# Chunk maps and recurrence steps of RWKV-7 as 64x64 matmuls with alternating row halves

### Which function is being tuned?

```python
def step(S, inp):                      # RWKV-7, one token, 16 heads of 64x64 state
    r_t, w_t, k_t, v_t, kk_t, a_t = inp
    s_kk = jnp.einsum('bhij,bhj->bhi', S, -kk_t)
    S = (S * w_t[:, :, None, :]
         + s_kk[..., :, None] * (kk_t * a_t)[:, :, None, :]
         + v_t[..., :, None] * k_t[:, :, None, :])
    return S, jnp.einsum('bhij,bhj->bhi', S, r_t)

A = sink_window_attention(q, k, v, sinks, rel_bias)          # own chunk only
B = rwkv7_time_mix(...)                                      # scan of step over 512 tokens
mix = (sigmoid(gA) * (A @ WbA) + sigmoid(gB) * (B @ WbB)) @ W_out
x = x + rms_norm(mix, post_mix_g)
ff = square(relu(rms_norm(x, pre_ffn_g) @ w_ff_up)) @ w_ff_down
return x + rms_norm(ff, post_ffn_g)
```

### Which lines change?

Three things. (1) A map product with 128 output rows becomes two with 64 output rows, and the order alternates the two halves of the contraction rows. (2) A step's product over 128 rows becomes two over 64 rows that add up in the same PSUM place: the state part and the value part. The value part of the next chunk stands between the state parts of this one. States and values have tiles of their own; the first chunk has no state part, so the zero state goes. A step now uses two banks, and VectorE scales by halves of the heads on 128 partitions instead of by row halves on 64. (3) The last two transposes of values (6 and 7) move ahead of the last map product; VectorE copies half of those values before it adds the last map's addend.

```diff
+    V = [at_kib(f"V{C}", [2, KC, CH], k) for C, k in enumerate((102, 110, 114, 34))]
+    St = at_kib("St", [KC, CH], 184)
...
             for s_ in range(8):
-                for o in range(2):
-                    r = mm(bank(o)[:, CH * s_:CH * s_ + CH], RA[C][side(o), 8 * hh + s_, :], XB[n % 2][side(o), s_, :],
-                           start=True, stop=True)
+                for g in range(2):
+                    for o in range(2):
+                        r = mm(bank(o)[side(g), CH * s_:CH * s_ + CH], RA[C][side(o), 8 * hh + s_, CH * g:CH * g + CH],
+                               XB[n % 2][side(o), s_, :], start=True, stop=True)
             r.then_inc(S("mg_mm"), 1)
...
-                    if 4 <= n < 7:
+                    if n >= 4:
                         values_to_tokens(2 * (n - 4))
                     panel_mm(ready[0])
+                    if n == 7:
+                        values_to_tokens(7)
                     maps(n)
                     if 4 <= n < 7:
                         values_to_tokens(2 * (n - 4) + 1)
...
+        def value_part(c, m, e):
+
+            return mm(bank(2 * (c % 2) + m // 4)[side(e), CH * m:CH * m + CH], chunk_map(c, e, m, side(1 - e)),
+                      V[c // 2][side(1 - e), c % 2, m, :], start=(m % 4 == 0), stop=False, skip_group_check=True)
+
+        def state_part(c, m, e):
+
+            return mm(bank(2 * (c % 2) + m // 4)[side(e), CH * m:CH * m + CH], chunk_map(c, e, m, side(e)),
+                      St[side(e), m, :], start=False, stop=True, skip_group_check=True)
+
+        pe.wait_ge(S("xb_ev"), 8)
+        for g in range(2):
+            pe.wait_ge(S(("v_even", "v_odd")[g]), 4)
+            for m in range(4 * g, 4 * g + 4):
+                for e in range(2):
+                    value_part(1, m, e)
         pe.wait_ge(S("map_ev"), 8)
...
+        for g in range(2):
+            for m in range(4 * g, 4 * g + 4):
+                for e in range(2):
+                    r = value_part(0, m, e)
+            r.then_inc(S("s_mm"), 1)
+        for c in range(1, NCH):
+            for g in range(2):
+                pe.wait_ge(S("st"), 2 * (c - 1) + g + 1)
+                for m in range(4 * g, 4 * g + 4):
+                    if c + 1 < NCH:
+                        value_part(c + 1, m, 0)
+                    state_part(c, m, 0)
+                    r = state_part(c, m, 1)
+                    if c + 1 < NCH:
+                        r = value_part(c + 1, m, 1)
+                r.then_inc(S("s_mm" if c + 1 < NCH else "y_mm"), 1)
...
         for c in range(NCH - 1):
-            for e in range(2):
-                dve.wait_ge(S("s_mm"), 2 * c + e + 1)
-                TT(SV[(c + 1) % 6][side(e), e], v8(bank(c % 2))[side(e)], wc[side(e), :, c:c + 1].to_broadcast([64, KC, HD]), M_) \
+            for g in range(2):
+                ms_ = slice(4 * g, 4 * g + 4)
+                dve.wait_ge(S("s_mm"), 2 * c + g + 1)
+                TT(St[:, ms_, :], v8(bank(2 * (c % 2) + g))[:, ms_, :], wc[:, ms_, c:c + 1].to_broadcast([P, 4, HD]), M_) \
                     .then_inc(S("st"), 1)
```

More of the change, by code:

```diff
@@ L152, in build @@
     addend = [at_kib(f"addend{i}", [2, 8, CH], k) for i, k in enumerate((184, 106))]
-    SV = [at_kib(f"SV{i}", [2, KC, CH], k) for i, k in enumerate((102, 110, 114, 18, 22, 34))]
+    V = [at_kib(f"V{C}", [2, KC, CH], k) for C, k in enumerate((102, 110, 114, 34))]
+    St = at_kib("St", [KC, CH], 184)
     XS = at_kib("XS", [2, NBLK, BLK, BLK], 106)
@@ L241, in hcol, with chunk_map @@
         return 8 * hh + 4 * e + mm
-    def chunk_map(c, e, m):
-        return RA[c // 2][:, 8 * (m // 4) + 2 * (m % 4) + e, CH * (c % 2):CH * (c % 2) + CH]
+    def chunk_map(c, e, m, rows):
+        return RA[c // 2][rows, 8 * (m // 4) + 2 * (m % 4) + e, CH * (c % 2):CH * (c % 2) + CH]
     def side(e):
@@ L502, in _ @@
                     apart(nc.gpsimd.tensor_copy(by_side(b, o, e)[side(e)], eye[side(e)]))
-        pool.wait_ge(S("lv_mm"), 20)
-        for e in range(2):
-            apart(ms(SV[0][side(e), e].rearrange("p a b -> p (a b)"), 0.0))
         pool.wait_ge(S("rb_ev"), 4)
@@ L901, in _ @@
                 turn(ytmp[1], 5, four)
[L903 to L908, removed]
-        pe.wait_ge(S("map_ev"), 8)
[L911 to L927, removed]
+        def value_part(c, m, e):
[4 more added lines that the diff above has]
+                      St[side(e), m, :], start=False, stop=True, skip_group_check=True)
@@ L1214, in values_out @@
             if C == 3:
-                act.wait_ge(S("s_mm"), 4)
-            if C == 2:
                 act.wait_ge(S("xb_mm"), 6)
@@ L1220, in values_out @@
                 for e in range(2):
-                    r = A(SV[(2 * C + o) % 6][side(1 - e), e, 4 * g:4 * g + 4, :], by_head[side(o), :, e, :], ACT.Copy)
+                    r = A(V[C][side(1 - e), o, 4 * g:4 * g + 4, :], by_head[side(o), :, e, :], ACT.Copy)
             r.then_inc(S(v), 1)
@@ L1251, in _ @@
             attention(u)
-        for n in (6, 7):
-            values_out(n)
         act.wait_ge(S("turned"), 6)
@@ L1529, in _, with maps_out @@
                     n = 4 * pair + 2 * s + hh
[L1530 to L1539, removed]
+                    def maps_out():
+                        dve.wait_ge(S("mg_mm"), n + 1)
+                        dve.wait_ge(S("kt_ev"), n + 1)
+                        after(dve, "aside", 8 + 4 * (n - 5) if n >= 6 else 0)
+                        for o in range(2):
+                            r = TT(RA[C][:, 8 * hh:8 * hh + 8, CH * o:CH * o + CH], v8(bank(o)), addend[n % 2][:, o], A_)
+                        r.then_inc(S("map_ev"), 1)
+                    if n < 7:
+                        maps_out()
+                    if n >= 4:
+                        v, by_head = n - 4, bank(7).rearrange("p (m e j) -> p m e j", m=4, e=2)
+                        dve.wait_ge(S("v_mm"), 2 * v + 2)
+                        if v == 3:
                             dve.wait_ge(S("xb_mm"), 6)
@@ L1542, in _ @@
                             for e in range(2):
-                                r = nc.vector.tensor_copy(SV[2 * V + o][side(1 - e), e, 4:8, :], by_head[side(o), :, e, :])
+                                r = nc.vector.tensor_copy(V[v][side(1 - e), o, 4:8, :], by_head[side(o), :, e, :])
                         r.then_inc(S("v_odd"), 1)
+                    if n == 7:
+                        maps_out()
                     if n == 5:
@@ L1598, in _ @@
             dve.wait_ge(S("y_mm"), i + 1)
-            y_i = half(v8(bank(1 + 2 * i)), i)
+            y_i = half(v8(bank(2 + i)), i)
             nc.vector.tensor_reduce(stat(0, i), y_i, AX, A_).then_inc(S("gn"), 1)
```

### What does the profiler show before the change?

How to read it: one execution, slowest core, us unless ns; L and a number is a source line. 1 busy time by engine, 2 the same in 40 slices (tenths; PEclk the granted TensorE clock), 3 DMA queues, 4 the chain that set the end, 5 groups by cost and what they waited for, 6 DMA issues and landing times.

```text
span 417.8 us, 8577 instructions; the slowest of 8 cores (410.6 to 417.8 us)
## 1 busy us (share of the span) xinstructions
PE 360.3 (86%) x3692; PEld 226.3 (54%) x3692; DVE 201.3 (48%) x321; ACT 165.0 (39%) x284; POOL 44.2 (11%) x102
## 2 busy tenths in 40 slices
PE   0799999999997959977899999998977989996564
PEld 0675777686773644414876697666963323331121
DVE  1876798646685649986821254156563120000001
ACT  2877888956553375035255301743211011110000
POOL 7101111211010001315310000021000000000000
PEclk9999999999999899999999999999896989999999
DMA  7967532115504804799058640364999999999991
GB/s 184 257 194 158 99 99 103 60 42 138 190 1 108 249 11 122 231 288 304 16 144 294 210 155 3 108 200 137 291 333 306 314 322 326 331 343 322 311 338 49
DMA packets 25493, 80.34 MB, mean 192 GB/s; under 512 B 2096, under 2 KB 6352, under 8 KB 25456
## 3 DMA queue, kind: packets, MB, share of 16 engines
q1 hardware_dynamic: 22880, 77.24, 59.5%
q10 hardware_dynamic: 2576, 2.56, 3.0%
HBM read 78.74 MB, written 1.05 MB: 191 GB/s over the span
## 4 chain that ended last, share of the span: by engine, by line
PE 65%; DMA 17%; DVE 9%; ACT 6%; issue 2%; ACTq 0%; DVEq 0%
PE PS L563 18%; PE PS L520 17%; DMA panel<-w_down 10%; PE PS L718 7%; DMA ring<-w_in 4%; PE PS L907 4%; PE PS L827 4%; DMA raw<-w_slab 3%; PE PS L817 2%; PE PS L635 1%; PE PS L569 1%; DVE sqs L1342 1%; DVE r1l L1312 1%; PE PS L791 1%; PE PS L838 1%
## 5 line engine op out<-in xcount | busy, mean ns | idle before, releaser
L520 PE MATMUL PS<-r1h,whi 128*128 128x512 f32 x136 | 55.9, 411 | 13.4 <-DVE wlo L1330 12.7
L520 PE MATMUL PS<-r1h,wlo 128*128 128x512 f32 x136 | 53.7, 395 | 0.0
L520 PE MATMUL PS<-r1l,whi 128*128 128x512 f32 x136 | 53.7, 395 | 0.0
L563 PE MATMUL PS<-panel,f 128*64 128x512 f32 x128 | 30.5, 600 | 12.5 <-DMA panel<-w_down 12.5
L520 PEld LDWEIGHTS PS<-r1h,whi 128*128 128x128 f32 x136 | 25.9, 191 | 28.3 <-DVE wlo L1330 12.7
L563 PE MATMUL PS<-ring,hown 128*64 128x512 f32 (+1 forms) x116 | 36.3, 608 | 5.2 <-DMA ring<-w_in 4.5
L1656 DVE TENSOR_TENSOR scaled<-PS,row_b 128x512 f32<-128x512 f32 x1 | 0.7, 692 | 71.7 <-ACT sqo L1269 71.7
L563 PE MATMUL PS<-panel,hf 128*64 128x512 f32 x128 | 29.8, 618 | 0.0
L520 PEld LDWEIGHTS PS<-r1h,wlo 128*128 128x128 f32 x136 | 25.9, 191 | 5.8
L520 PEld LDWEIGHTS PS<-r1l,whi 128*128 128x128 f32 x136 | 26.0, 191 | 5.2 <-issue 0.2
L563 PEld LDWEIGHTS PS<-panel,f 128*64 128x64 f32 x128 | 9.1, 136 | 33.0 <-issue 33.0
(11 more groups left out here) (249 smaller groups left out, 618.1 us busy)
## 6 DMA issues: line engine op xcount, KB each, us to landing
panel<-w_up SPq DMA_DIRECT2D x16, 1024.0 KB, 17.7
panel<-w_down SPq DMA_DIRECT2D x16, 1024.0 KB, 23.1
ring<-w_in SPq DMA_DIRECT2D x29, 512.0 KB, 5.8
raw<-w_slab SPq DMA_DIRECT2D x16, 512.0 KB, 4.1
panel<-w_br SPq DMA_DIRECT2D x4, 1024.0 KB, 9.3
ring<-w_br SPq DMA_DIRECT2D x8, 512.0 KB, 4.0
panel<-w_out SPq DMA_DIRECT2D x4, 1024.0 KB, 8.5
xs<-xT SPq DMA_DIRECT2D x4, 512.0 KB, 11.5
```

The source lines that it names most:

```text
L520: r = mm(bank(bank_), w[n % 3][:, kc, :], x[:, kc, :], start=(kc == 0 and k == 0), stop=(kc == KC - 1 and k == 2))
L563: r = mm(out_, lhs(k0 + i), w, start=start, stop=stop)
```

### How fast was the old version?

| | |
|---|---|
| time, median of 3 runs | 418.73 us (417.82 to 420.24) |
| profiled execution, its own time | 419.49 us |
| span of its slowest core, shown below | 417.8 us (cores 410.6 to 417.8) |
| mean granted clock of that core | 0.977 |
| TensorE busy | 360.3 us (86%) |
| VectorE busy | 201.3 us (48%) |
| ScalarE busy | 165.0 us (39%) |
| moved by DMA | 80.34 MB |
| chain that ended last | TensorE 65%, DMA 17%, VectorE 9%, ScalarE 6% |

### Faster or slower?

Run time went up by 0.75%.

| | before | after |
|---|---|---|
| median of 20 runs | 419.02 us | 422.03 us |
| ratio, 95% interval | | 1.0075 (1.0056 to 1.0093) |
| profiled execution, its own time | 419.49 us | 424.14 us |
| span of its slowest core | 417.8 us (core 4) | 422.4 us (core 7) |
| spans of the eight cores | 410.6 to 417.8 | 407.7 to 422.4 |

The kernel became 0.75% slower where 1.6% faster was forecast.

The account below looks back on a forecast made before the run. TensorE was taken to bound the kernel up to about 291 us, then the weight transfers. Transfers starting 5.6 us sooner plus about 1 us from panels 8 and 9 gave 6.6 us less, 412.1 us, 8 in 10 between 409.0 and 418.5.

Parts of the forecast that it names:

- Map products on four quarters of the array overlap: Map product batches: all four quarters run at once, about 34 ns a product, 1.1 us a batch instead of 1.93.
- The weight transfers start 5.6 us sooner: Start of the panel queue: eight map batches save 6.6 us, two moved transposes cost 1.0, so it comes 5.6 us sooner.
- A step falls from 1.87 to about 1.2 us: Recurrence: each step falls from 1.87 to about 1.2 us, y some 12 instead of 20 us behind the last map.
- What the steps gain is mostly lost: Recurrence steps: their gain is TensorE time ahead of a DMA wait, so mostly lost; no size of its own.
- y frees its five rooms before the queue needs them: Transfer queue: earlier y frees five rooms in time, panels 8 and 9 no longer wait until 296.99 us; about 1 us.
- The strongest way to the other side: Map products: quarters sharing columns, or weight loads, don't overlap; start 1 to 2 us later, about 420.0; slower by over 0.5%: 0.09.

### Why was the prediction wrong?

**Main cause.** The new recurrence uses up instructions faster than they arrive while the DMA engines carry weights. TensorE stands still three times, each time at a border of 256 instructions, 9.9 us in all on the slowest core (7.4 to 10.0 over the eight), and waits for nothing else. Each pause ends 1.0 to 1.6 us after a 16 KB packet of the queue of instructions has landed. The same kernel with the weight transfers held back until y stood 1.8 us instead of 9.0 on core 4: there the packets mostly start 0.7 to 1.3 us after the border instead of 2.3 to 5.6 us, and take 0.9 to 1.4 us in both. The recurrence became 5.5 us longer (25.0 instead of 19.5 us from the start of the weight transfers to the recurrence's output y, mean of cores 4 to 7). Its last output frees the places in memory (rooms) of five weight panels of 1 MB, and the DMA engines, which set the end, stood nearly still for 3.8 to 5.0 us around it on every core, which they did on none before.

**Map products on four quarters of the array overlap: right.** The forecast halved the 67 ns of products that alternate between two quarters on a diagonal, to 34 ns a product and 1.1 us a batch. A batch, 16 products before and 32 now, took 1.09 us instead of 1.93. The Trainium skill, "TensorEngine Tiling (Array Packing)", section "Available Configurations", lists 64x64 as four tiles. The trace agrees: 32 such products took 1.09 us.

**The weight transfers start 5.6 us sooner (6.6 us from eight batches of map products, less 1.0 for two moved transposes): the size was off.** Measured, from the first product of the triangular solve to the start of the transfers, on cores 4 to 7: 2.2 us less (94.2 instead of 96.4 us). The first four batches gave 3.4 us. The stretch from the fourth to the fifth then grew by 3.3 us (34.7 instead of 31.4). Of these 2.1 are pauses by "issue", the long one behind the fourth batch at a border of 256 instructions too; behind it the granted clock was 0.70 from 236 to 241 us on core 4, where before it was 1.00. The last four gave 2.1 us net of the transposes. With the map products alone changed the stretch was also 94.2 us, and the whole from the triangular solve to the end 3.7 to 4.0 us shorter; cores 4 to 7 spanned 2.7 to 3.0 us less. So the smaller gain alone would have left the kernel faster.

**A step falls from 1.87 to about 1.2 us, so y comes some 12 us after the last map product instead of 20: this step failed.** y came 25.8 to 27.0 us after the start of the last batch of map products on cores 4 to 7, where it had been 20.7 to 22.3. The forecast set no cost for bringing the instructions in. The pace of the work itself was nearly as forecast: the first block of 256 instructions of the new steps, two steps, was used up in 2.6 us (295.41 to 298.02 us, core 7), 1.3 us a step. But a step had become 128 instructions (64 MATMULs and 64 loads) where it had been 64. The kernel before used a block in four steps, 7.75 us (299.57 to 307.32 us, core 4), and its next packet had landed 1.9 us ahead of the border: the old step was just slow enough to be fed. The new one uses a block in 2.6 us, and with weights moving the next was there 5.9 to 7.9 us after the last one had begun, the first two times on each of the eight cores. Products over all 128 rows with alternating column halves, which need half the instructions, had no such pause, and y came 16.3 us after the start of the transfers.

The Trainium skill, "Runtime: NRT & Kernel Launch", section "Instruction fetch mechanics", has instructions refilled over a DMA queue in blocks of 16 KiB, 256 instructions, and calls the cost "mostly hidden". The trace agrees on the block, with 256 instructions between pauses and 16 KB a packet. It differs on the cost: 9.9 us of pauses on the slowest core.

**What the steps gain is mostly lost, as TensorE time ahead of a DMA wait, and y frees its five rooms before the queue needs them, with panels 8 and 9 sent sooner, about 1 us more: wrong in sign.** Panels 8 and 9 did go out at once. A gain of the steps is lost in part: with the column halves alternating y came 2.4 us sooner than with the map products alone changed, and the sum of the stages was 1.0 to 1.3 us less. A loss isn't. y frees the rooms of panels 11 to 15, and the queue before it holds only five panels and own x, 5.5 MB. At 300 GB/s (the DMA rate from 291 to 306.5 us, core 4 of the kernel after) that is 18 us, so by this estimate y may come up to some 18 us behind the start of the transfers without being seen. Before it came at 19.5 us, with the DMA engines 0.95 busy; at 25 us it showed.

**The strongest way to the other side named the wrong rival.** It had quarters that don't overlap, and 420.0 us. They do overlap, so that this lies nearer to the 422.03 us measured is chance. With the steps and the transposes alone changed, and the old map products, the stretch from the triangular solve to the end grew by 4.4 to 5.2 us.

**The lower clock follows the pauses rather than causes the loss.** 0.94 instead of 0.98 over the span, 0.55 behind a pause. Without weight traffic the recurrence of the same kernel ran at 1.00; with the map products alone changed cores 4 to 7 had 0.964 to 0.979. Behind the first two pauses the low clock cost nothing on core 7: a block was used up in 3.3 and 3.6 us instead of 2.6, and TensorE then stood until the next one was there. What the lower clock adds elsewhere wasn't measured apart.

**Open.** The median grew by 3.0 us, the stretch from the first product of the triangular solve to the end by 1.2 on cores 4 to 7 and by 0.7 over all eight. That product itself started 1.0 us later (mean of the eight cores, 193.2 and 194.2 us), ahead of all changed work. In the kernel with the weights held back, which is the same up to there, it started at 193.1 us, so this is more likely a difference between executions. It was not followed why the stretch behind y is 2.1 us shorter in the kernel after. That the packet of instructions starts late because weights are moving is shown by holding them back. That it stands in line behind packets of weights on its DMA engine is inferred.

### What carries over to other kernels?

Count instructions, not only products: where products are cut smaller so that they overlap, TensorE may ask for blocks of 256 instructions faster than the queue brings them, above all while weights fill the DMA engines. Here a block came every 7.0 to 7.6 us in the middle of such a stretch. Look for "issue" waits spaced by a fixed number of instructions, and for the packets of the queue of instructions just ahead of their ends. What helped here were wider products that overlap as well (column halves over all 128 rows: 16.3 us against 25.0); work with few instructions in between may help too, which no run shows. Before writing off a stage as hidden behind transfers, find what its last output releases, and how much longer it may take before the transfers run dry.

### What did the runs show of the hardware?

- Instructions of TensorE come in blocks of 256, one 16 KB packet each. With the DMA engines 0.9 to 1.0 busy with weights the packet that ends a pause started up to 5.6 us after the border of the block, and the next border was crossed 5.9 to 7.9 us after the last. With them 0.02 busy it mostly started 0.7 to 1.3 us after the border, and a block took 3.1 to 3.5 us on core 4, pauses included. The packet itself took 0.9 to 1.4 us in both, and TensorE went on 1.0 to 1.6 us after it had landed.
- Products on all four quarters of the array overlap: 32 of 64x64 by 64 columns, float32, took 1.09 us, 34 ns each; 16 with 128 output columns and alternating row halves took 1.93 us.
- Behind a pause of 3.7 to 4.3 us TensorE was granted 0.55 to 0.57 of its clock for the next block on core 7.
